# A recurrent layer's gates and scans placed among the chunks of its input projection

## The diff under test

The two functions for the recurrent layer's input projection and its recurrence become one, in one block. A list of 20 slots fixes the order on TensorE: 16 projection chunks and four gate blocks (negative numbers), of two channels each. A chunk fills one four-bank region of PSUM, a gate block four of them in turn; two regions alternate. In the slot after a gate block come its powers, one slot later its roots and scans, on tiles for two channels (`A`, `b_of`, `r_of`), which the next block uses again. The tiles for eight channels (`lru_r`, `lru_a`) are gone: the scan writes into `u_T`. The product with the gate path, on GpSimd for six of eight channels before, is on VectorE. The first two chunks are interleaved, three of eight weight tiles deep. What is left out of the diff computes as before.

```diff
-def input_projection(nc, bank, io, k, name, layer, weights, xn_T, u_T, n_m, z_m, back, branch=None):
...
-def recurrence(nc, bank, io, k, u_T, branch, outs):
...
+REC_SLOTS = [0, 1, 2, 3, -1, 4, 5, 6, -2, 7, 8, 9, -3, 10, 11, -4, 12, 13, 14, 15]
+def recurrent_layer(nc, bank, io, k, u_T, outs):
+    N, NX, NBLK = len(REC_SLOTS), KC, 4
+    CONV_OPS, SCAN_OPS = 11, 11
+    block_at = lambda s: -1 - REC_SLOTS[s] if 0 <= s < N and REC_SLOTS[s] < 0 else None
+    chunk_at = lambda s: REC_SLOTS[s] if 0 <= s < N and REC_SLOTS[s] >= 0 else None
+    n_units = lambda s: 1 if REC_SLOTS[s] >= 0 else 4
+    unit0 = lambda s: sum(n_units(x) for x in range(s))
+    end = lambda s: unit0(s) + n_units(s)
+    STATE = unit0(N - 1)
+    place = lambda s: unit0(s) + (1 if s == N - 1 else 0)
+    region = lambda u: bank[:, 4 * (u % 2):4 * (u % 2) + 4, :]
...
+        A = sb("a", [P, 2, T])
+        r_even = sb("r_even", [P, T])
+        xn_T = u_T[:, 0:KC, :]
+        raw = lambda c: u_T[:, KC + c % 4, :]
+        hist_rows = u_T[0:32, KC + 4, 0:D]
+        b_of = u_T[:, KC + 5:KC + 7, :]
+        r_of = lambda p: u_T[:, 2 * KC - 1, :] if p else r_even[:]
+        rows_out = A[0:36, 0, 0:D]
...
+            @block.sync
+            def _(sp):
+                def load(s):
+                    if s >= 2:
+                        sp.wait_ge(w_hi_d, s - 1)
+                        sp.wait_ge(w_lo_d, s - 1)
+                    if chunk_at(s) is not None:
+                        m = chunk_at(s)
+                        for half in (slice(0, KC // 2), slice(KC // 2, KC)):
+                            sp.dma_start(kmajor(w_raw[:, s % 2, :])[:, half, :],
+                                         io["r_w_in"][0].rearrange("(k p) f -> p k f", p=P)[:, half, m * P:m * P + P]).then_inc(w_in[s % 2], 16)
+                        return
+                    for g, name in enumerate(("r_w_a", "r_w_x")):
+                        sp.dma_start(gmajor(w_raw[:, s % 2, :])[:, g], io[name][0, block_at(s), :, :].rearrange("(k p) f -> p k f", p=P)
+                                     ).then_inc(w_in[s % 2], 16)
...
+                for s in range(N):
+                    load(s)
...
+            @block.gpsimd
+            def _(pool):
...
+                for c in range(NX):
+                    pool.wait_ge(a_d, c + 1)
+                    pool.wait_ge(ix_d, c + 1)
+                    pool.tensor_tensor(b_of[:, c % 2, :], A[:, c % 2, :], A[:, c % 2, :], ALU.mult).then_inc(sq_d, 1)
+            @block.scalar
+            def _(act):
+                def w_high(s):
+                    act.wait_ge(w_in[s % 2], 32 * (s // 2 + 1))
+                    if s >= 2:
+                        act.wait_ge(u_done, end(s - 2))
+                    act.activation(w_hi[:, s % 2, :], w_raw[:, s % 2, :], ACT.Copy).then_inc(w_hi_d, 1)
...
+                def evacuate(s):
+                    m, u = chunk_at(s), unit0(s)
+                    if 4 <= m < 12:
+                        act.wait_ge(conv_own, CONV_OPS * (m - 3))
+                    if m > 12:
+                        act.wait_ge(own_s, SCAN_OPS * NBLK)
+                    act.wait_ge(u_done, u + 1)
+                    out = raw(m) if m < NX else u_T[:, m, :]
+                    act.activation(rows4(out), quarters(region(place(s))), ACT.Copy if m < NX else ACT.Silu).then_inc(u_out, 1)
+                def sigmoids(s):
+                    n = block_at(s)
+                    if n:
+                        act.wait_ge(own_s, SCAN_OPS * n)
+                    for c in range(2):
+                        ch, u = 2 * n + c, unit0(s) + 2 * c
+                        act.wait_ge(u_done, u + 1)
+                        act.activation(rows4(r_of(c)), quarters(region(u)), ACT.Sigmoid, bias=feat[:, F_BA + ch:F_BA + ch + 1]).then_inc(u_out, 1)
+                        act.wait_ge(u_done, u + 2)
+                        act.activation(rows4(b_of[:, c, :]), quarters(region(u + 1)), ACT.Sigmoid, bias=feat[:, F_BX + ch:F_BX + ch + 1]
+                                       ).then_inc(u_out, 1)
+                def powers(s):
+                    n = block_at(s)
+                    if n == 0:
+                        act.wait_ge(rate_done, 1)
+                    act.wait_ge(u_out, end(s))
+                    for c in range(2):
+                        ch = 2 * n + c
+                        act.activation(A[:, c, :], r_of(c), ACT.Exp, scale=rate[:, ch:ch + 1]).then_inc(a_d, 1)
+                        act.wait_ge(a_d, ch + 1)
+                        act.activation(r_of(c), r_of(c), ACT.Tanh, scale=rate[:, ch:ch + 1]).then_inc(th_d, 1)
+                def roots(n):
+                    for c in range(2):
+                        act.wait_ge(v_d, 2 * n + c + 1)
+                        act.activation(r_of(c), r_of(c), ACT.Sqrt, scale=-1.0).then_inc(sqrt_d, 1)
+                x_high(0)
+                x_high(1)
...
+                w_high(0)
+                x_high(2)
+                w_high(1)
+                for kc in range(3, KC):
+                    x_high(kc)
+                for s in range(1, N):
+                    if s + 1 < N:
+                        w_high(s + 1)
+                    if chunk_at(s - 1) is not None:
+                        evacuate(s - 1)
+                    if s == 1:
+                        act.wait_ge(dve_rate, 2)
+                        act.activation(t8[:, 1, :], t8[:, 0, :], ACT.Exp, scale=-1.0).then_inc(act_rate, 1)
+                    if s == N - 1:
+                        act.wait_ge(r_ps, 1)
+                        act.activation(rows_out, bank[0:36, 4 * (STATE % 2):4 * (STATE % 2) + 2, :].rearrange("p a n -> p (a n)"), ACT.Copy
+                                       ).then_inc(r_sb, 1)
+                    if block_at(s + 1) is not None:
+                        n = block_at(s + 1)
+                        act.wait_ge(conv_own, CONV_OPS * (2 * n + 2))
                         for c in range(2):
+                            act.activation(xc_hi[:, c, :], u_T[:, 2 * n + c, :], ACT.Copy).then_inc(xc_hi_d, 1)
+                    if block_at(s - 2) is not None:
+                        roots(block_at(s - 2))
+                    if block_at(s) is not None:
+                        sigmoids(s)
+                    if block_at(s - 1) is not None:
+                        powers(s - 1)
+                evacuate(N - 1)
+            @block.vector
+            def _(dve):
...
+                own = Chain(dve, own_s)
...
+                    dve.wait_ge(w_hi_d, s + 1)
+                    dve.tensor_tensor(w_lo[:, s % 2, :], w_raw[:, s % 2, :], w_hi[:, s % 2, :].bitcast(F32), ALU.subtract).then_inc(w_lo_d, 1)
+                def xc_low(n):
+                    for c in range(2):
+                        dve.wait_ge(xc_hi_d, 2 * n + c + 1)
+                        dve.tensor_tensor(xc_lo[:, c, :], u_T[:, 2 * n + c, :], xc_hi[:, c, :].bitcast(F32), ALU.subtract).then_inc(xc_lo_d, 1)
+                def conv(s):
+                    ch = chunk_at(s)
+                    cv = Chain(dve, conv_own, ch * CONV_OPS)
+                    x, out = raw(ch), u_T[:, ch, :]
+                    out_s = out[:, NP:T].rearrange("p (b t) -> p b t", t=NTOK)
+                    tap = lambda w: feat[:, ch + F_CW + 8 * w:ch + F_CW + 8 * w + 1]
+                    dve.wait_ge(u_out, end(s))
...
+                    cv.done(dve.tensor_scalar(out, x, tap(CW - 1), feat[:, ch + F_CB:ch + F_CB + 1], ALU.mult, ALU.add))
+                    for w in range(CW - 1):
+                        n = CW - 1 - w
+                        cv.wait()
+                        cv.done(dve.scalar_tensor_tensor(out[:, n:NP], x[:, 0:NP - n], tap(w), out[:, n:NP], ALU.mult, ALU.add))
+                        cv.done(dve.scalar_tensor_tensor(out_s, pad[:, :, w:w + NTOK], tap(w), out_s, ALU.mult, ALU.add))
...
+                def expm1(s):
+                    n = block_at(s)
+                    for c in range(2):
+                        dve.wait_ge(u_out, unit0(s) + 2 * c + 2)
+                        dve.wait_ge(xc_lo_d, 2 * n + c + 1)
+                        dve.tensor_tensor(u_T[:, 2 * n + c, :], u_T[:, 2 * n + c, :], b_of[:, c, :], ALU.mult).then_inc(ix_d, 1)
+                    for c in range(2):
+                        dve.wait_ge(th_d, 2 * n + c + 1)
+                        dve.wait_ge(sq_d, 2 * n + c + 1)
+                        dve.scalar_tensor_tensor(r_of(c), b_of[:, c, :], 1.0, r_of(c), ALU.add, ALU.mult).then_inc(v_d, 1)
+                def recur(n):
+                    two = slice(2 * n, 2 * n + 2)
+                    for c in range(2):
+                        dve.wait_ge(sqrt_d, 2 * n + c + 1)
+                        own.done(dve.tensor_tensor(b_of[:, c, :], u_T[:, 2 * n + c, :], r_of(c), ALU.mult))
...
+                    for c in range(2):
+                        for at in (slice(NP, T), slice(0, NP)):
```

(253 more changed lines are left out.)

176 lines of the change are left out of this document (removed).

## The computation

```python
def rglru_mixer(h, conv_buf, h0, w_in, conv_w, conv_b, w_a, b_a, w_x, b_x, lam, w_o):
    B, T, _ = h.shape
    xb, z = jnp.split(h @ w_in, 2, axis=-1)
    xpad = jnp.concatenate([conv_buf.astype(xb.dtype), xb], axis=1)
    new_conv = xpad[:, -(CONV_W - 1):]
    xc = conv_b + xpad[:, 0:T] * conv_w[0]
    for k in range(1, CONV_W):
        xc = xc + xpad[:, k:k + T] * conv_w[k]
    xr = xc.reshape(B, T, LRU_BLOCKS, LRU_BW)
    r = jax.nn.sigmoid((jnp.einsum('btnw,nwv->btnv', xr, w_a) + b_a).astype(jnp.float32)).reshape(B, T, LRU_WIDTH)
    i = jax.nn.sigmoid((jnp.einsum('btnw,nwv->btnv', xr, w_x) + b_x).astype(jnp.float32)).reshape(B, T, LRU_WIDTH)
    log_a = -LRU_C * r * jax.nn.softplus(-lam.astype(jnp.float32))
    a = jnp.exp(log_a)
    b = jnp.sqrt(-jnp.expm1(2.0 * log_a)) * (i * xc.astype(jnp.float32))

    def step(hc, ab):
        hc = ab[0] * hc + ab[1]
        return hc, hc

    h_last, hs = lax.scan(step, h0.astype(jnp.float32), (a.transpose(1, 0, 2), b.transpose(1, 0, 2)))
    y = hs.transpose(1, 0, 2).astype(h.dtype)
    return (y * jax.nn.silu(z)) @ w_o, new_conv, h_last
```

## The kernel as it stood

| | before |
|---|---|
| median of the runs | 1596.71 us |
| profiled execution, its span | 1597.9 us |
| PE busy (matmul) | 1395.8 us (87%) |
| DVE busy | 732.8 us (46%) |
| ACT busy | 510.6 us (32%) |
| POOL busy | 195.3 us (12%) |
| first weight split of this input projection (DVE L778) starts | 1134.25 us |
| last product with the gate path (DVE L1966) starts, 2.48 us | 1470.96 us |
| first split of the output projection (ACT L1641) starts | 1476.94 us |

### Its profile

How to read it: one execution, slowest core, us unless ns; L and a number is a source line. 1 busy time by engine, 2 the same in 40 slices (tenths; PEclk the granted TensorE clock), 3 DMA queues, 4 the chain that set the end, 5 groups by cost and what they waited for, 6 DMA issues and landing times. The chain is left out here.

```text
span 1597.9 us, 25602 instructions
## 1 busy us (share of the span) xinstructions
PE 1395.8 (87%) x10572; PEld 1119.0 (70%) x10572; DVE 732.8 (46%) x1009; ACT 510.6 (32%) x736; POOL 195.3 (12%) x166
## 2 busy tenths in 40 slices
PE   4799999799998999979999999899599998900997
PEld 2698899687887878735555555587599997900685
DVE  2514132054262534477888783421665202388432
ACT  4321221134242433412222221433422323561422
POOL 0400000000000000022333220021100000063121
PEclk8799999899999999979999999899799998955999
DMA  9444610110010122276878760642211101000431
GB/s 313 148 156 133 214 43 16 33 34 0 26 33 26 33 77 88 52 292 259 286 298 317 307 256 29 209 132 86 63 53 39 39 26 53 0 0 5 170 105 66
DMA packets 102807, 180.51 MB, mean 113 GB/s; under 512 B 14757, under 2 KB 68907, under 8 KB 94538
## 3 DMA queue, kind: packets, MB, share of 16 engines
q1 hardware_dynamic: 88906, 95.50, 19.1%
q0 software_dynamic: 13824, 83.89, 13.7%
HBM read 162.10 MB, written 14.65 MB: 111 GB/s over the span
## 5 line engine op out<-in xcount | busy, mean ns | idle before, releaser
L79 PE MATMUL bank<-in_x_hi,in_w_hi 128*128 128x272 f32 x992 | 293.4, 296 | 12.1 <-DVE in_x_lo L788 6.8
L81 PE MATMUL bank<-in_x_hi,in_w_lo 128*128 128x272 f32 x992 | 290.6, 293 | 0.0
L80 PE MATMUL bank<-in_x_lo,in_w_hi 128*128 128x272 f32 x992 | 289.3, 292 | 0.0
L79 PEld LDWEIGHTS bank<-in_x_hi,in_w_hi 128*128 128x128 f32 x992 | 190.5, 192 | 20.1 <-issue 14.3
L80 PEld LDWEIGHTS bank<-in_x_lo,in_w_hi 128*128 128x128 f32 x992 | 190.8, 192 | 0.1
L81 PEld LDWEIGHTS bank<-in_x_hi,in_w_lo 128*128 128x128 f32 x992 | 190.2, 192 | 0.0
L1464 PE MATMUL bank<-u_T,q_rows 32*64 32x512 f32 x2560 | 146.1, 606 | 0.0
L79 PE MATMUL bank<-out_w_hi,out_g_hi 128*128 128x512 f32 (+1 forms) x288 | 115.3, 400 | 10.6 <-DVE out_w_lo L1705 10.5
L1093 PE MATMUL bank<-u_T,arena 128*128 128x272 f32 (+1 forms) x512 | 120.5, 396 | 3.1 <-DVE q_lo L1020 3.1
L1093 PEld LDWEIGHTS bank<-u_T,arena 128*128 128x128 f32 x512 | 98.4, 194 | 23.3 <-DVE q_lo L1020 4.8
L81 PE MATMUL bank<-out_w_hi,out_g_lo 128*128 128x512 f32 (+1 forms) x288 | 114.0, 396 | 0.0
(11 more groups left out here) (273 smaller groups left out, 2346.1 us busy)
## 6 DMA issues: line engine op xcount, KB each, us to landing
u_T<-in_w_ada SPq DMA_DIRECT2D x12, 2048.0 KB, 9.1
in_w_raw<-in_r_w_in SPq DMA_DIRECT2D x16, 512.0 KB, 3.9
in_w_raw<-in_a_w_in SPq DMA_DIRECT2D x15, 512.0 KB, 4.1
x_tiles<-in_x_prompt SPq DMA_DIRECT2D x8, 512.0 KB, 11.4
g_mid<-u_T SPq DMA_DIRECT2D x4, 1024.0 KB, 4.0
out_w_raw<-in_a_w_o SPq DMA_DIRECT2D x8, 512.0 KB, 6.2
u_T<-g_mid SPq DMA_DIRECT2D x8, 512.0 KB, 5.9
out_x_in<-in_x_prompt SPq DMA_DIRECT2D x8, 512.0 KB, 4.7
```

The source lines that it names most:

```text
L79: pe.matmul(out, w_hi, x_hi, start=start, stop=False)
L80: pe.matmul(out, w_hi, x_lo, start=False, stop=False)
L81: return pe.matmul(out, w_lo, x_hi, start=False, stop=stop)
```

## A guess before measuring

The prediction took TensorE to bound the recurrent layer while it has matmuls and the scans afterwards; removing 80 + 3 + 4 + 5 us and giving back 5 nets 87, so 1596.7 - 87 is about 1509 us, range 1499 to 1522.

## Timing with the edit

Run time went down by 5.7%.

The changed kernel took 1508.93 us (median of four runs, 1504.68 to 1510.09) against 1598.75 us before (four runs, 1592.56 to 1601.51). The ratio is 0.943, 95% interval 0.941 to 0.946: 89.8 us less. The profiled executions, whose lines follow, took 1597.9 and 1506.1 us, 91.8 us apart.

The account below looks back on a forecast made before the run.

Parts of the forecast that it names:

- gap ahead of the gates: Recurrent layer, before the gate matmuls: TensorE's 7.8 us wait for the first gate weights was to be removed.
- TensorE bounds the joined part: Joined projection and gates: TensorE sets the end while it has matmuls; no work moves off it, scans go under matmuls.
- 20 slots of 96 matmuls: TensorE's work in the joined part: 11.9 us a slot at 0.124 us a matmul, 238 us in all.
- The chain fits beside them: VectorE under the slots: about 20 us a channel pair, about 170 us in all with weight splits and products.
- The wait of 72.3 us: After the gate matmuls: TensorE's wait for the state rows that close the scans, 72.3 us, was to be removed.
- the restart: TensorE after the gap before the gates: 33 matmuls in 10 us against 80 at full pace; about 3 us removed.
- second dip and interleaved start: Recurrent layer: a smaller second dip and the interleaved start were together put at 4 us removed.
- evacuations and the last product: End of the joined part: an evacuation of 1.07 us twice and the last product give back 3.5 us.
- the handover of 4.8 us: TensorE's wait ahead of the output projection: 4.8 us, expected to stay.
- a stop in the fourth block: Fourth gate block: its sigmoids wait for the third block's scans, giving back about 1.5 us.
- the state transposes, their store and a warmer output projection: End of the recurrent layer and start of the output projection: together 5 us removed.
- The way it could have been slower: Gate blocks: each 22 us chain holds TensorE through shared tiles, plus 3 us low clock; about 1609 us, slower 0.02.

## Review

### Why the prediction held, and which of its terms did not

**The main cause.** The powers, roots and scans of the recurrence, which left TensorE without work, now run under its matmuls. Left out of the kernel before, that work brought 70.2 us (1600.36 to 1530.17 us); left out of the changed kernel, it brought nothing clear of the noise (ratio to the kernel before 0.942 against 0.943). With every instruction of the changed kernel kept, but TensorE held after each gate block until that pair's scans were done, it took 1579.97 us, 71 us of the gain lost: 62.7 us of stops came back, and some 8 us more, as matmuls ran slower behind each stop (62 in 9.19 us behind the first, where 0.126 us each makes 7.8 us). The rest of the gain is not the chain's: with it left out of both kernels they were still 25.5 us apart (1530.17 to 1504.67 us). The traces put this down to the gap ahead of the gates, the clock, an earlier start and a shorter end; no run takes these apart.

**TensorE bounds the joined part.** I said 20 slots of 96 matmuls (a slot is one projection chunk or one gate block) would run nearly without a stop, 238 us in all. They ran from 1135.94 to 1382.60 us, 246.66 us with 0.97 us idle. I had sized a slot a little too short: a window counts a matmul that lies across its edge, so that 161 in 20 us made 0.124 us. One weight split of ScalarE starts with each slot; three in a row in the changed kernel (start, us, line) are 12.1 us apart, 0.126 us a matmul:

```profile
1211.13 1.06 ACT L1674 ACTIVATE rec_w_hi<-rec_w_raw 128x1024 fp32r<-128x1024 f32 x1 [3.96 <-PE bank L81]
1223.23 1.06 ACT L1674 ACTIVATE rec_w_hi<-rec_w_raw 128x1024 fp32r<-128x1024 f32 x1 [6.65 <-PE bank L81]
1235.34 1.06 ACT L1674 ACTIVATE rec_w_hi<-rec_w_raw 128x1024 fp32r<-128x1024 f32 x1 [8.08 <-PE bank L81]
```

That is 242 us for 20 slots. The rest is the start at the low clock (172 matmuls in the first 24 us, 0.140 us each), the state transposes (1.0 us) and the idle time. The slip entered no term of the sum, which went by differences.

**The chain fits beside them.** I allowed 20 us of VectorE for a pair of channels and 170 us in all; it was busy for 160 us of the 246.66 us. I had priced a scan at 3.0 us, the mean before. That mean held waiting for GpSimd; in the changed kernel each took 2.27 us. The error was on the safe side.

**The wait of 72.3 us.** The term was right as a sum and incomplete as a reason. I took all of it for the chain's own length. With the products moved to VectorE and nothing else changed, the kernel before took 1588.22 us, 12 us less: part of the wait was GpSimd's products slowing the scans and their neighbours on VectorE, which I had not seen in the rows.

**The gap ahead of the gates and the restart.** 7.8 us went, as said, with another 1.8 us stop inside the gates; two stops of 0.9 us together came. I gave 33 matmuls in 10 us as the pace of the restart; that is no pace, as TensorE stood idle for 3.1 of the 10 us. They took 6.93 us, 0.21 us each, some 2.8 us more than at 0.126 us, so the 3 us that I took for it stand. For clock, second dip and interleaved start I put 3 + 4 us. TensorE's busy time fell by 3.63 us, and the first product came 3.28 us sooner behind the attention layer, 6.9 us together. But by the order in the traces the sooner start came from splitting the first two tiles of x while the first weights were still on their way, and the weights before the other tiles, so that TensorE waited 3.0 us instead of 6.8 us; the interleaving itself cannot have done much, since a matmul of the first stretch took 0.143 us before and 0.140 us after.

**The end was overcharged: the step that failed.** I took 3.5 us for evacuations and the last product, kept the handover of 4.8 us (TensorE's wait for the barrier ahead of the output projection) beside them, and took 1.5 us for a stop in the fourth block. From the last matmul to the output projection it took 3.41 us in all, where I had 8.3 us; 5 us that I took off for the state transposes, their store and a warmer output projection made up for part of it. The old handover had waited for that store: the output projection began 3.7 us after its issue in the kernel before, and also with the chain left out, but with the products on VectorE, where the store was issued 7.4 us ahead of the last product's end, it began 0.9 us behind that end. In the changed kernel it is issued at 1371 us, under the last chunk. The timeline of the changed kernel from its last projection chunk on, all engines (start, us, engine and line):

```profile
1382.67 1.08 ACT L1689 ACTIVATE u_T<-bank 128x1088 f32<-128x1088 f32 x1 [11.60 <-PE bank L81]
1383.78 1.29 DVE L1829 TENSOR_TENSOR u_T<-u_T 128x1088 f32<-128x1088 f32 x1 [12.30 <-ACT u_T L1689]
1385.97 0.85 SPq L1380 DMA_DIRECT2D u_T<-in_r_w_o  x2
...
1386.01 1.22 PE L1538 MATMUL bank<-gate_parts,c_sel_p 128*128 128x512 f32 x2 [3.44 <-PEq L1932]
```

The evacuation and the product fill 1382.67 to 1385.07 us, and the barrier needs 0.9 us more. The stop in the fourth block was 0.6 us, and its reason was another than mine. I had its sigmoids wait for the third block's scans; what TensorE waited for was a PSUM region, still holding the projection chunk ahead, whose SiLU came late by a change of ScalarE's table (1.28 us):

```profile
1323.40 0.39 PE L79 MATMUL bank<-rec_xc_hi,rec_w_hi 128*128 128x272 f32 x1 [0.59 <-ACT u_T L1689]
```

On the other hand the warmer output projection gave only 0.85 us. All in all, beside the wait of 72.3 us, I had the end give 5 - 3.5 = 1.5 us; it gave 3.2 us (75.65 + 0.85 us, less 72.3 us and the 1.0 us of transposes that moved under the chunks).

**The total.** I forecast 87 us less than 1596.71 us, the median then known. The gain was 89.8 us from 1598.75 us, the median with the run made beside the changed kernel. The sum itself, 1596.7 - 87, is 1509.7 us and not 1509. That 1509 met 1508.93 us so closely is luck: 2.0 us of a higher median before and 0.7 us of rounding cancelled the 2.8 us by which the gain was larger than forecast, the overcharged end among them. The four runs themselves lie 5.4 us apart.

**The way it could have been slower** was that each block's chain holds TensorE up through shared tiles. It does not, because the blocks stand three or four slots apart, 36 us or more: the shared tiles are free before the next sigmoids. Four slots leave 12.5 us between a pair's last copy and the next block's first sigmoid; the three slots ahead of the fourth block leave only 0.8 us (1323.88 to 1324.66 us).

### What to carry to other kernels

When one engine bounds a stage and then waits for a serial chain on others, cut the chain into pieces as small as the bounding engine's units and put each piece one or two units behind the unit that feeds it, with enough units between pieces for the tiles to come free. Price the gain from the bounding engine's waits and the fit from the other engines' busy time; a mean that differs from the fastest instance of the same instruction (3.05 against 2.26 us here) hides a wait that can be had separately. Look for what else such a joining takes out of the bounding engine's way: here the store of the state rows and the weight loads of the next block.

### What the runs showed of the hardware that I had not expected

- VectorE's scans lasted twice as long beside GpSimd's products (4.51 against 2.26 us), and the small one ahead of each nearly ten times (2.49 against 0.26 us). The durations fit turns by whole instructions: 2.49 us is one GpSimd product (the shortest took 2.47 us), and GpSimd's first product of each two took 4.55 us, a scan of 2.26 us and then itself.
- After a break of 3.4 us in TensorE's work, with the clock still granted in full during it, the next stage did not stay warm: its first two matmuls took 1.22 us, the next two 1.97 us, and the granted clock was 0.50 (1.2 GHz) over 1387.3 to 1389.3 us. With the chain left out of the changed kernel the break was 2.1 us; there the same pairs took 1.10 and 1.07 us, at a granted clock of 1.00 (2.4 GHz). That is one execution of each.
- ScalarE now changes its tables more often: 18 loads of 1.28 us in the joined part against 12 before. ScalarE had room for them, busy for 119 us of 247 us; what they cost TensorE was the stop of 0.6 us in the fourth gate block.
